# A feed-forward and pooling kernel: the turned input loaded as a second layout, raw weights in quadrants, four banks for the transposes of normed rows

### What is the reference?

```python
def rms_norm(x, g):
    y = x * lax.rsqrt(jnp.mean(x * x, axis=-1, keepdims=True) + EPS)
    return y * g

def pool_mixer(h, w, scale):             # windows of 2, 4, 8, 16 rows, 256 columns each
    for g, win in enumerate(POOL_WINDOWS):
        lo = jnp.maximum(t - win // 2, 0)
        hi = jnp.minimum(t + win // 2, S)
        mean = (cs[hi] - cs[lo]) / (hi - lo)           # cs: running sum over rows
        outs.append(mean - h[:, :, 256 * g:256 * (g + 1)])
    y = jnp.einsum('bsgc,gce->bsge', jnp.stack(outs, axis=2), w).reshape(B, S, D)
    return y * scale

def sqrelu_mlp(h, w_up, w_down):         # 1024 -> 4096 -> 1024
    a = jax.nn.relu(jnp.einsum('bsd,df->bsf', h, w_up))
    return jnp.einsum('bsf,fd->bsd', a * a, w_down)

x = x + pool_mixer(rms_norm(x, norm_mix_g), pool_w, pool_scale)
x = x + sqrelu_mlp(rms_norm(x, norm_mlp_g), w_up, w_down)
return rms_norm(x, final_norm_g)
```

### What was edited?

The input comes in a second layout, `x_turned`, channels by rows with the halos in place, and a DMA loads one window of it at a time. The rows' factors of the first norm are spread over the partitions by five matmuls with a matrix of ones for each group (`set_diag`, `spread_rs`, `keep_rs`, behind the second product of step 3), and GpSimd multiplies them into the loaded window (`scale_turned`). The transposes of the window, the norming on ScalarE and the copies out of PSUM are gone. The window sums and the scaling of their ends are made on VectorE. `pool_out` comes behind the fourth up tile and writes two banks of its own, no longer ring banks, and one instruction adds them to the rows. The raw weights of the second layer are loaded in four quadrants, each as soon as its own last reader is done, instead of two halves. At a boundary the transposes of the normed rows go through four banks (two of them those of the up tiles), four transposes ahead of the first product.

```diff
 
+        xh = halo_room[0:2 * HALO, :]
+        rs_diag = halo_room[:, 0:GT + 2 * HALO]
+        ones = halo_room[:, D - P:D]
...
         def h2_bank(m, d):
-            if m is FIRST and d % 6 > 1:
-                return ring_ps[:, d % 6 - 2, :]
-            return mix_ps[:, d % (6 if m is FIRST else 2), :]
+            if m is FIRST:
+                return ring_ps[:, d % 6 - 2, :] if d % 6 > 1 else mix_ps[:, d % 6, :]
+            return (mix_ps if d % 4 < 2 else up_ps)[:, d % 2, :]
...
-            def load_raw(n, k):
+            def load_raw(n, k, h):
 
                 if n > 0:
-                    sp.wait_ge(w_lo_done, NP * (n - 1) + (P7 if k == 0 else P2) + 1)
-                sp.dma_start(wd_raw[:, 2 * k:2 * k + 2, :], w_down[2 * n + k]).then_inc(raw_in[k], 16)
+                    last, sums = {(0, 0): (P1, 1), (0, 1): (P7, 2), (1, 1): (P3, 3), (1, 0): (P2, 4)}[k, h]
+                    sp.wait_ge(t_done, 4 * (n - 1) + sums)
+                    sp.wait_ge(w_lo_done, NP * (n - 1) + last + 1)
+                sp.dma_start(b_quad(k, h), w_down[2 * n + k][:, :, h * HALF:(h + 1) * HALF]
+                             ).then_inc(raw_in[NH * k + h], 16)
...
+            def load_turned(m, w):
+
+                v = WINDOWS * (m - 1) + w
+                if v >= 2:
+                    sp.wait_ge(diff_done, v - 1)
+                sp.dma_start(xt[:, w % 2, :, :], x_turned[m - 1, w]).then_inc(xt_in[w % 2], 16)
+
...
                     load_rows(g + 1)
                     load_halos(g + 1)
                     load_ends(g + 1)
+                    load_turned(g + 1, 0)
+                    load_turned(g + 1, 1)
                     load_pool_w(g + 1, 0)
+                if 0 < n < PAIRS:
+                    load_raw(n, 0, 0)
                 store_w(q0 + 3)
+                if 0 < n < PAIRS:
+                    load_raw(n, 1, 1)
                 load_w(q0 + 5)
                 store_w(q0 + 4)
                 load_w(q0 + 6)
                 store_w(q0 + 5)
                 load_w(q0 + 7)
                 if 0 < n < PAIRS:
-                    load_raw(n, 0)
+                    load_raw(n, 0, 1)
                 store_w(q0 + 6)
                 load_w(q0 + 8)
                 if 0 < n < PAIRS:
-                    load_raw(n, 1)
+                    load_raw(n, 1, 0)
                 store_w(q0 + 7)
                 load_w(q0 + 9)
                 store_w(q0 + 8)
                 load_w(q0 + 10)
                 if mixes and WINDOW_STEP <= s < WINDOW_STEP + WINDOWS - 1:
                     load_pool_w(g + 1, s - WINDOW_STEP + 1)
+                if mixes and WINDOW_STEP <= s < WINDOW_STEP + WINDOWS - 2:
+                    load_turned(g + 1, s - WINDOW_STEP + 2)
...
+            def keep_rs(m):
+
+                act.wait_ge(rs_spread, SPREADS * m)
+                if m > 1:
+                    act.wait_ge(xt_scaled, CT * WINDOWS * (m - 1))
+                nc.scalar.copy(rs_b[:, HALO:HALO + GT], mix_ps[:, 0, :]).then_inc(rs_b_done, 1)
+                nc.scalar.copy(rs_b[:, 0:HALO], mix_ps[:, 1, 0:HALO]).then_inc(rs_b_done, 1)
+                nc.scalar.copy(rs_b[:, HALO + GT:HT], mix_ps[:, 1, HALO:2 * HALO]).then_inc(rs_b_done, 1)
 
             def split_pooled(m, w):
                 act.wait_ge(diff_done, WINDOWS * (m - 1) + w + 1)
+                if w > 0:
+                    act.wait_ge(pool_full, WINDOWS * (m - 1) + w)
                 nc.scalar.copy(dt_hi[:, :, :], sums[w % 2][:, :, HALO:HALO + GT]).then_inc(dt_hi_done, 1)
...
                 windows = mixes and 0 <= w < WINDOWS
-                if windows:
-                    keep_turned(g + 1, w)
                 activate(4 * n)
                 split_wu(4 * n + 2)
                 split_a(q0 + 2)
                 split_w(q0 + 3)
                 split_a(q0 + 3)
                 split_w(q0 + 4)
-                if windows:
-                    keep_turned_halos(g + 1, w)
+                if mixes and s == WINDOW_STEP:
+                    keep_rs(g + 1)
                 if mixes and s == MIXED_STEP:
                     mixed_stats(g + 1)
                 activate(4 * n + 1)
@@ -687,18 +670,16 @@
                 split_w(q0 + 6)
                 if mixes and s == STATS_STEP:
                     row_stats(g + 1)
-                if windows:
-                    split_pooled(g + 1, w)
                 if mixes and s == MIXED_STEP:
                     norm_mixed(g + 1)
                 activate(4 * n + 2)
                 split_wu(4 * n + 4)
                 split_a(q0 + 6)
+                if windows:
...
@@ -716,10 +697,10 @@
                 split_h2(g, 4)
                 split_h2(g, 5)
                 split_a(q0 + P3)
+                split_h2(g, 6)
+                split_h2(g, 7)
                 split_w(q0 + P4)
                 split_a(q0 + P4)
-                split_h2(g, 6)
-                split_h2(g, 7)
                 split_w(q0 + P7)
                 split_a(q0 + P7)
                 split_w(q0 + P2)
...
             def add_pooled(m, w):
-                c = slice(w * WC, (w + 1) * WC)
-                for half in range(2):
-                    r = TURN[(m, w, half)]
-                    rows = xr[:, 2 * half:2 * half + 2, c]
-                    dve.wait_ge(ring_full, r + 1)
-                    nc.vector.tensor_tensor(rows, ring_pair(r)[:, :, 0:WC], rows, ALU.add).then_inc(ring_read, 1)
+                rows = xr[:, :, w * WC:(w + 1) * WC]
+                dve.wait_ge(pool_full, WINDOWS * (m - 1) + w + 1)
+                nc.vector.tensor_tensor(rows, mix_ps[:, :, :].rearrange("p b (i c) -> p (b i) c", c=WC), rows,
+                                        ALU.add).then_inc(pool_read, 1)
+
+            def set_diag(m):
+
+                dve.wait_ge(rs_x_done, m)
+                if m > 1:
+                    dve.wait_ge(rs_spread, SPREADS * (m - 1))
+                nc.vector.memset(ones, 1.0).then_inc(diag_done, 1)
+                nc.vector.tensor_tensor(rs_diag[:, 0:GT].rearrange("p (j t) -> p j t", t=P),
+                                        ident[:, :].unsqueeze(1).to_broadcast([P, TT, P]),
+                                        rs_x[:, 0:TT].unsqueeze(2).to_broadcast([P, TT, P]),
+                                        ALU.mult).then_inc(diag_done, 1)
+                nc.vector.tensor_scalar(rs_diag[:, GT:GT + 2 * HALO], ident[:, 0:2 * HALO], rs_x[:, TT:NORMS], None,
+                                        ALU.mult).then_inc(diag_done, 1)
 
...
+            def window_sum(m, w, level):
+
+                if level > w:
+                    return
+                src, dst = xt[:, w % 2, :, :] if level == 0 else sums[(level - 1) % 2], sums[level % 2]
+                before = SUM_STEPS[WINDOWS] * (m - 1) + SUM_STEPS[w] + level
+                shift, first = 2 ** level, HALO - 2 ** w
+                n = GT + 2 ** (w + 1) - 2 * shift
+                to = 2 ** w if level == w else 0
+                if level == 0:
+                    dve.wait_ge(xt_scaled, CT * (WINDOWS * (m - 1) + w + 1))
+                    if WINDOWS * (m - 1) + w > 0:
+                        dve.wait_ge(dt_lo_done, WINDOWS * (m - 1) + w)
+                else:
+                    dve.wait_ge(summed, before)
+                nc.vector.tensor_tensor(dst[:, :, first + to:first + to + n], src[:, :, first:first + n],
+                                        src[:, :, first + shift:first + shift + n], ALU.add).then_inc(summed, 1)
+
+            def scale_ends(m, w):
+
+                ends_of = sums[w % 2][:, :, HALO:HALO + GT].rearrange("p c (a b) -> p c a b", b=HALO)
+                both = ends_of[:, :, 0:GT // HALO:GT // HALO - 1, :]
+                dve.wait_ge(ends_in, 16 * m)
+                dve.wait_ge(summed, SUM_STEPS[WINDOWS] * (m - 1) + SUM_STEPS[w + 1] - 1)
+                nc.vector.tensor_tensor(both, both, end_scale[:, w, :, :, :], ALU.mult).then_inc(summed, 1)
+
             def subtract_own(m, w):
                 dve.wait_ge(summed, SUM_STEPS[WINDOWS] * (m - 1) + SUM_STEPS[w + 1])
                 s = sums[w % 2][:, :, HALO:HALO + GT]
-                nc.vector.scalar_tensor_tensor(s, s, 0.5 ** (w + 1), ht[:, :, HALO:HALO + GT],
+                nc.vector.scalar_tensor_tensor(s, s, 0.5 ** (w + 1), xt[:, w % 2, :, HALO:HALO + GT],
                                                ALU.mult, ALU.subtract).then_inc(diff_done, 1)
 
...
+                if windows and w > 0:
+                    window_sum(g + 1, w, 0)
+                    window_sum(g + 1, w, 1)
                 split_wu(4 * n + 3)
                 if n > 0:
...
                     split_a(q0 + P7)
                     split_w(q0 + P2)
                 if windows:
-                    subtract_own(g + 1, w)
-                    split_pooled(g + 1, w)
+                    if w == 0:
+                        window_sum(g + 1, w, 0)
+                    window_sum(g + 1, w, 2)
+                    window_sum(g + 1, w, 3)
                 split_wu(4 * n + 4)
```

(138 more changed lines are left out.)

28 lines of the change are left out of this document (9 added, 19 removed).

### What did one profiled run look like?

The page is one execution under the profiler, slowest core; times in us unless marked ns, Lnnn a source line. Parts: engine busy times, 40 slices in busy tenths (PEclk is TensorE's granted clock), DMA queues, the critical chain, the costliest instruction groups (busy, mean ns, idle before and its releaser), DMA issues.

```text
span 1788.4 us, 20968 instructions
## 1 busy us (share of the span) xinstructions
PE 1756.3 (98%) x8156; PEld 1461.8 (82%) x8156; DVE 1122.7 (63%) x1178; ACT 761.4 (43%) x1186; POOL 158.7 (9%) x139
## 2 busy tenths in 40 slices
PE   8999999999999999999999999999999999999996
PEld 8888887778888888888888888888888888888885
DVE  6678888786555564765555647645556575445447
ACT  6556554554343335344333344343333543233232
POOL 4000112001001120010011200000112010000001
PEclk9999999999999999999999999999999999999998
DMA  7597766668856665668666555776665657666654
GB/s 266 218 348 281 265 252 242 245 263 326 307 212 224 223 224 212 247 242 295 243 223 223 213 212 204 280 295 223 224 224 212 235 205 273 240 223 239 233 202 163
DMA packets 80902, 432.67 MB, mean 242 GB/s; under 512 B 8860, under 2 KB 10780, under 8 KB 42916
## 3 DMA queue, kind: packets, MB, share of 16 engines
q1 hardware_dynamic: 57764, 347.44, 52.6%
q10 hardware_dynamic: 23040, 83.90, 13.8%
HBM read 360.00 MB, written 71.30 MB: 241 GB/s over the span
## 4 chain that ended last, share of the span: by engine, by line
PE 89%; DVE 6%; ACT 1%; DMA 1%; issue 1%; POOL 1%; ACTq 0%; SPq 0%; POOLq 0%; DVEq 0%
PE up_ps L1169 16%; PE up_ps L1171 16%; PE up_ps L1170 16%; PE ring_ps L1188 13%; PE ring_ps L1190 13%; PE ring_ps L1189 13%; DVE m_acc L832 1%; PE ring_ps L1213 1%; DVE w_slot L765 1%; PE ring_ps L1215 1%; PE ring_ps L1214 1%; DVE a_slot L773 1%; PE mix_ps L1198 1%; DVE wu_lo L756 1%; DMA wd_raw<-w_down 1%
## 5 line engine op out<-in xcount | busy, mean ns | idle before, releaser
L756 DVE TENSOR_TENSOR wu_lo<-wu_raw,wu_hi 128x1024 fp32r<-128x1024 f32 x158 | 195.8, 1239 | 579.7 <-ACT wu_hi L496 579.7
L1169 PE MATMUL up_ps<-h_hi,wu_hi 128*128 128x512 f32 x1280 | 501.4, 392 | 0.6 <-DVE h_lo L897 0.6
L1171 PE MATMUL up_ps<-h_hi,wu_lo 128*128 128x512 f32 x1280 | 498.5, 389 | 0.0
L1170 PE MATMUL up_ps<-h_lo,wu_hi 128*128 128x512 f32 x1280 | 498.5, 389 | 0.0
L533 ACT ACTIVATE a_raw<-up_ps 128x512 f32<-128x512 f32 x160 | 95.3, 596 | 509.0 <-PE up_ps L1171 509.0
L832 DVE TENSOR_TENSOR m_acc<-ring_ps,m_acc 128x1024 f32<-128x1024 f32 x245 | 298.6, 1219 | 18.8 <-PE ring_ps L1190 18.4
L1188 PE MATMUL ring_ps<-w_slot,a_slot 128*128 128x512 f32 x760 | 296.8, 391 | 1.1 <-DVE m_acc L832 1.1
L1190 PE MATMUL ring_ps<-w_slot,a_slot 128*128 128x512 f32 x760 | 295.9, 389 | 0.0
L1189 PE MATMUL ring_ps<-w_slot,a_slot 128*128 128x512 f32 x760 | 295.7, 389 | 0.0
L1171 PEld LDWEIGHTS up_ps<-h_hi,wu_lo 128*128 128x128 f32 x1280 | 240.2, 188 | 50.5
L1169 PEld LDWEIGHTS up_ps<-h_hi,wu_hi 128*128 128x128 f32 x1280 | 240.3, 188 | 49.4 <-DVE h_lo L897 1.2
(11 more groups left out here) (136 smaller groups left out, 1642.2 us busy)
## 6 DMA issues: line engine op xcount, KB each, us to landing
w_slot<-w_cache SPq DMA_DIRECT2D x134, 1024.0 KB, 5.1
w_more<-w_cache SPq DMA_DIRECT2D x90, 1024.0 KB, 5.1
wu_raw<-w_up ACTq DMA_DIRECT2D x160, 512.0 KB, 3.2
w_cache<-w_slot SPq DMA_DIRECT2D x56, 1024.0 KB, 4.9
wd_raw<-w_down SPq DMA_DIRECT2D x16, 1024.0 KB, 8.7
xr<-x SPq DMA_DIRECT2D x20, 512.0 KB, 7.6
out<-m_acc SPq DMA_DIRECT2D x20, 512.0 KB, 5.6
pw_slot<-pw_cache SPq DMA_DIRECT2D x16, 512.0 KB, 4.3
```

Of the source, the lines that this page charges most:

```text
L756: nc.vector.tensor_tensor(wu_lo[:, u % FT, :, :], wu_raw[:, u % FT, :, :], wu_hi[:, u % FT, :, :].bitcast(f32), ALU.subtract).then_inc(wu_ ...
L1169: nc.tensor.matmul(o, hi, h2_hi[:, d, :], start=(d == 0), stop=False)
L1170: nc.tensor.matmul(o, hi, h2_lo[:, d, :], start=False, stop=False)
L1171: last = nc.tensor.matmul(o, lo, h2_hi[:, d, :], start=False, stop=(d == DT - 1))
```

### What were the times without the change?

| | before |
|---|---|
| time, median of 3 runs (lowest to highest) | 1790.03 us (1789.79 to 1791.59) |
| profiled execution: its time, its span | 1790.22 us, 1788.4 us |
| granted TensorE clock, mean | 0.996 |
| TensorE busy | 1756.3 us (98%), 8156 matmuls |
| VectorE busy | 1122.7 us (63%) |
| ScalarE busy | 761.4 us (43%) |
| GpSimd busy | 158.7 us (9%) |
| chain that ended last | PE 89%, DVE 6%, ACT 1%, DMA 1%, issue 1%, POOL 1% |
| HBM read, written | 360.00 MB, 71.30 MB |

### Did it help?

The kernel now needs 1.2% less time.

The kernel takes 1770.48 us (median of four runs, 1769.78 to 1771.26) against 1790.81 us before: a ratio of 0.9884, with a 95% interval of 0.9867 to 0.9902. The forecast was 1771 us.

What follows compares the result with a forecast made beforehand. The prediction took TensorE to bound the kernel, busy 1756.3 of 1788.4 us. Its terms, -17.6 + 2.8 - 2.5 - 2 = -19, gave 1771 us, range 1763 to 1779.

Steps and rivals of the forecast that it cites:

- ten transposes a window: TensorE's stream: a window's eight transposes cost about 0.88 us, its two halo transposes 0.22; sixteen windows lose both, -17.6 us.
- The spread: TensorE: five small matmuls added in each of four groups, estimated at 0.14 us each like the transposes, +2.8 us.
- The waits of the first group: Group 0: TensorE's waits shrink by 2 to 3 us; GpSimd's relief and VectorE's added sums nearly cancel; -2.5 in the sum.
- The step that failed: the boundary: Boundaries between groups: four banks should give back 2 us, TensorE having stood 2.44 us at the first.
- Quadrant loads: Raw weight loads: quadrants touch a wait that TensorE hardly feels; no term in the sum.
- The feared way to the other side: VectorE, in order with the sums, delays `pool_out` and products over 1.2 us in each of 16 windows: 1792 us; slower 0.06.

### Why was the prediction right in its sum, and which of its terms were wrong?

The change made the kernel 20.3 us faster, 1790.81 to 1770.48 us, ratio 0.9884 (0.9867 to 0.9902), and the forecast was 1771 us. The direction and the main cause were right. The forecast summed -17.6 us for the transposes, +2.8 for the spread of the rows' factors, and -4.5 for waits in the first group and at the boundaries, -19.3 in all. The traces give -17.6, +4.6 and -3.5 for these, and -3.8 for a term that the forecast left out. That these errors offset each other to 1 us is luck.

- **Main cause: ten transposes a window left TensorE's stream.** The forecast said that TensorE is busy for 98% of the span and that the transposes of 16 windows cost 17.6 us. That step holds: in groups 1 to 3 the eight transposes of a window took 0.88 us and the two of the halos 0.22, and the steps became shorter by at least these. With ten unused transposes a window put back into the changed kernel it took 1787.69 us, 17.2 us more, and each window's step grew by 0.98 to 1.06 us, 15.8 us together.
- **The spread was mis-sized.** The forecast took 0.14 us for each of five small matmuls, "like the transposes", which it had priced at 0.11, and 2.8 us in all. The trace has ten rows for them, eight of 0.11 us and two short ones, and with what comes before and behind them they cost 1.14 us a group, 4.6 us in all. One matmul of 128 columns in plain fp32 was two rows on TensorE, so the count of program lines was the wrong thing to price.
- **The waits of the first group were mis-sized.** The forecast said 2 to 3 us, since GpSimd's sums would no longer lengthen VectorE's instructions and VectorE's own sums would nearly cancel that. Steps 4 to 6 of this group (group 0) gained 7.9 us beside the terms that all groups share. With the sums alone put back on GpSimd the kernel took 1774.72 us, 4.2 us more, with 5.0 us of it in just these steps by the trace. So the sums do not cancel: the four of one window take 5.0 us on VectorE, and on GpSimd the same four lengthened four of VectorE's instructions by 7.4 us. The other 2.9 us are not separated. Before the change the pooling product waited 1.74 and 3.96 us for a ring bank there; with banks of its own these waits are gone. Behind the second of them the granted clock was 0.51 from 320.50 to 324.00 us, worth an estimated 1.7 us; the forecast had no term for the clock. Against these gains, steps 2 and 3 of the group lost 2.7 us, which the forecast did not have either. In step 2 a product waited 1.5 us for a low part of the activations; that wait was gone with the raw weights in two halves.
- **The pooling product in the later groups was left out of the sum.** Each window became 0.24 us shorter beyond the transposes, 3.8 us in 16 windows. In one of them the product's 24 matmuls took 3.02 us before and 2.82 after, and 0.15 us of that is at the start of the second half: from 586.51 to 586.90 the starts below are 0.39 us apart, where two paces are 0.24, and the eviction of the ring bank, begun at 585.39, ended at 586.62. That fits a wait for the bank. The change gave the product banks of its own and a later place in the step, and no run separates the two. The view of waits has only the two long waits of group 0; the small ones are seen only in the distances between starts.

```profile
585.19 0.28 PE L1213 MATMUL ring_ps<-pw_slot,dt_hi 128*128 128x256 f32 x1
...
586.51 0.29 PE L1215 MATMUL ring_ps<-pw_slot,dt_lo 128*128 128x256 f32 x1
586.67 0.39 PE L1213 MATMUL ring_ps<-pw_slot,dt_hi 128*128 128x256 f32 x1
586.90 0.28 PE L1214 MATMUL ring_ps<-pw_slot,dt_hi 128*128 128x256 f32 x1
...
588.21 0.40 PE L1169 MATMUL up_ps<-h_hi,wu_hi 128*128 128x512 f32 x1
```

- **The step that failed: the boundary.** The forecast said that four banks would give back 2 us, because TensorE stood 2.44 us in a stretch at the first one. By the list of waits TensorE waited 4.4 us for banks at the boundaries, but only 0.2 us of that at each of the later three, and these waits did go; yet the boundaries of groups 1 to 3 became 1.1 us longer each. With the boundary alone put back to two banks and its old order the kernel took 1766.96 us, 3.5 us less than with the change in full. At a later boundary TensorE now waits 0.52 and 0.76 us for the low parts of the activations, against 0.21 us for a bank before, which is the 1.1 us. The rows show where these waits come from: VectorE makes the low parts of the transposed rows in pairs of 1.40 us ahead of the low part that the next product needs, and TensorE stands in front of that product instead. Rows of VectorE and of TensorE at the boundary behind group 1, after the change:

```profile
722.14 1.40 DVE L917 SCALAR_TENSOR_TENSOR h_lo<-mix_ps,g_mlp_c,h_hi 128x512 fp32r<-128x512 f32 x2
723.46 1.21 DVE L815 TENSOR_TENSOR m_acc<-ring_ps,m_acc 128x1024 f32<-128x1024 f32 x1
724.59 0.68 DVE L754 TENSOR_TENSOR a_slot<-s_sum,a_slot 128x512 fp32r<-128x512 f32 x1
```
```profile
721.55 0.50 PE L1224 MATMUL ring_ps<-w_more,a_slot 128*128 128x512 f32 x1 [0.52 <-DVE a_slot L754]
...
725.33 0.50 PE L1224 MATMUL ring_ps<-w_slot,a_slot 128*128 128x512 f32 x1 [0.76 <-DVE a_slot L754]
```
The low part of the fourth product's operand (724.59, 0.68 us) follows a pair of low parts of transposed rows and an eviction; the product begins 0.76 us late, as its row says, at 725.33. So the wait moved from the transposes to the products, since the same engine has to empty the banks and feed the products. How much of it lies in the banks and how much in the new order on VectorE was not separated. At the first boundary the new form gained 0.5 us.

- **Quadrant loads changed nothing in the time**, as forecast: with the raw weights back in two halves the kernel took 1770.74 us against 1770.48, although the wait of 1.5 us in step 2 of the first group was gone with the halves.
- **The feared way to the other side did not come.** The forecast named as the strongest rival that VectorE, in order and with the sums to make, holds up the pooling product and the products. It did not in these windows: in steps 4 to 6 of groups 0 to 3 TensorE ran without a gap, 43.67 us each.

The contention of VectorE and GpSimd has a fine structure in the trace of the kernel before. Where GpSimd's sums cover over half of it, an instruction that subtracts two tiles of SBUF and takes 0.68 us otherwise took 1.75 to 2.32 us, 19 times of 19; an eviction that adds a pair of PSUM banks to a tile took 1.21 to 1.23 us in all its 245 calls, among them three that such sums cover. Not every instruction with two SBUF tiles was longer. Six subtractions of 128x1024 (`wu_lo`) kept their 1.22 to 1.23 us although GpSimd worked beside them: they had begun 0.04 or 0.12 us ahead of the GpSimd instruction, and that one took longer instead, 1.29 against 0.58 us for a scaling of the ends and 3.36 against 2.25 us for a sum. The Trainium skill, in "SBUF — State Buffer", section "Who interferes with whom", says that a VectorE instruction with two SBUF inputs contends with a GpSimd instruction that reads SBUF, and that one with at most one SBUF input does not, outside the two-port modes; the trace agrees, with these numbers. The same section of the Trainium skill says that the order of issue decides which of the two is blocked. The six subtractions agree, and so does one of 2.96 us in the run with the sums back on GpSimd: it began 0.91 us behind the start of a GpSimd sum of 2.79 us and ended 1.08 us behind the end of that sum.

### What carries over to other kernels?

Where one engine's stream is full, price a change by the distance between starts with and without the block, and multiply by how often it comes: work that a second layout of an input makes needless is then worth its whole length, as the transposes were here. Moving sums from GpSimd to an almost full VectorE can make VectorE freer, as it did here, where VectorE's instructions read two SBUF tiles and began while GpSimd was at work; look for its longest instructions of a form, not for its share. Before more buffers are given to a wait, look at what the engine that empties them does next: if it also feeds the waiting engine, the wait may only change its name, as at these boundaries.

### What did the runs show of the hardware?

A matmul of 128 columns with plain fp32 operands appeared as two rows of 0.11 us each.

The fall of TensorE's clock behind a wait was not the same in all runs. At the first boundary TensorE waited 3.02 us in the profiled run of the changed kernel and 3.04 us in that of the same kernel with ten transposes a window put back. The busy times behind that wait, of the changed kernel first and then of the other (stretch, its length, busy time of TensorE, its weight loads, VectorE, ScalarE and GpSimd, granted clock, share and rate of the DMA):
```profile
381.00:384.00 3.00, 3.00 (x14) 2.44 (x14) 3.00 (x4) 0.00 (x0) 0.00 (x0) 1.00 0.46 186
```
```profile
384.93:390.60 5.67, 5.67 (x13) 4.45 (x14) 5.67 (x7) 0.07 (x1) 0.00 (x0) 0.50 0.53 217
```
The one went on at the full 2.4 GHz, the other at half, 1.2 GHz, and its step with the boundary was 2.4 us longer and the step behind it 0.3. So a few microseconds of a time can hang on whether a fall comes. The timed runs with the transposes put back, 1784.98 to 1789.13 us, spread about as far; that the falls are the reason for their spread is not shown.
